# Tile splits ahead of the outputs, an earlier fold, and two units of the weight stream in one transfer

## What was changed

Four things are altered. The last `d_fold` of the differential attention comes behind half `end + 6`, not `end + FILL[-1]` (`end + 8`). In the stage of products with x, `y` of a half is placed behind the first of the two low splits made there, not ahead of both. From the first unit of `FA` 0 on, two units are one transfer of 2 MB with 16 KB for each partition, into pairs of slots that lie side by side; the pair is issued when both slots are free, and is waited for as a whole. And four units at the end are transferred in halves, not three. One of the slots of before (`roots`) and one more limited in time (`low`) take no unit of the paired part. The host lays the stream out in three arrays for this.

```diff
-LATE = 3
+LATE = 4
@@
+QUARTERS_AT, REST_AT = BASE_SLOTS + PLACE_OF.index("quarter0"), BASE_SLOTS + PLACE_OF.index("after_nsa")
+VD_AT = BASE_SLOTS + PLACE_OF.index("after_vd")
+
+PAIRED = [(0, 1), (2, 3), (4, 5), (QUARTERS_AT, QUARTERS_AT + 2), (QUARTERS_AT + 4, VD_AT), (VD_AT + 1, QUARTERS_AT + 1),
+          (QUARTERS_AT + 3, QUARTERS_AT + 5), (REST_AT, REST_AT + 1), (REST_AT + 2, REST_AT + 3)]
+FIRST_PAIRED = UNIT_NO[("FA", 0), 0]
@@ slots()
-    for u in range(UNITS):
+    for u in range(FIRST_PAIRED):
...
+    come = {slot: place for place, slot, until in free if until == HALVES}
+    for u in range(FIRST_PAIRED, UNITS, 2):
+        pair = min(PAIRED, key=lambda p: max(come[slot] for slot in p))
+        for i, slot in enumerate(pair):
+            of.append(slot)
+            before.append(held.get(slot))
+            held[slot] = u + i
+            come[slot] = DONE_AT[u + i]
@@ schedule()
-        fold_at = (CHUNK_AT[-2], end, end + 2, end + FILL[-1])[d]
+        fold_at = (CHUNK_AT[-2], end, end + 2, end + 6)[d]
@@
     for i in range(8):
         n = AT[("PX", i // 2), i % 2]
-        put(dve, n, "y", i)
+
         for q in range(2 * i + 2, min(2 * i + 4, 16)):
             put(act, n, "px_hi", q)
             put(dve, n, "px_lo", q)
+            if q % 2 == 0:
+                put(dve, n, "y", i)
+    put(dve, LAST["PX", 3], "y", 7)
@@ landed()
+            elif u in PAIR:
+                if part % 2 == 0:
+                    engine.wait_ge(pair_landed[PAIR[u]], 16 * PAIR_USE[u])
@@ SyncE
-            for u in range(4, UNITS - LATE):
+            for u in range(4, FIRST_PAIRED):
                 unit(u)
+            for u in range(FIRST_PAIRED, UNITS - LATE, 2):
+                slot_free(u)
+                slot_free(u + 1)
+                sp.dma_start(raw_pair[PAIR[u]][:, :], stream_pairs[(u - FIRST_PAIRED) // 2]).then_inc(pair_landed[PAIR[u]], 16)
             for u in range(UNITS - LATE, UNITS):
                 slot_free(u)
                 for part in range(2):
                     c = part * HALF
-                    sp.dma_start(raw[SLOT[u]][:, c:c + HALF], stream[u][:, c:c + HALF])\
+                    sp.dma_start(raw[SLOT[u]][:, c:c + HALF], stream_last[u - UNITS + LATE][:, c:c + HALF])\
                         .then_inc(late_landed[2 * (u - UNITS + LATE) + part], 16)
@@ own()
-                w = raw[SLOT[UNIT_NO[b, part // 2]]]
+                u = UNIT_NO[b, part // 2]
+                paired = FIRST_PAIRED <= u < UNITS - LATE
+                w, start = (raw_pair[PAIR[u]], (u - FIRST_PAIRED) % 2 * UNIT) if paired else (raw[SLOT[u]], 0)
```

More of the change, by code:

```diff
@@ L205 @@
 READ_BY = {name: max([DONE_AT[u] for u in range(UNITS) if SLOT[u] == BASE_SLOTS + i] + [PLACES[name][0]]) for i, name in enumerate(PLACE_OF)}
+PAIR = {u: next(n for n, p in enumerate(PAIRED) if SLOT[u] in p) for u in range(FIRST_PAIRED, UNITS)}
+PAIR_USE = {u: [PAIR[v] for v in range(FIRST_PAIRED, u + 1) if (v - u) % 2 == 0].count(PAIR[u]) for u in PAIR}
 USE = [SLOT[:u].count(SLOT[u]) + 1 for u in range(UNITS)]
@@ L380, in bucket_onehot, with build @@
     return (np.arange(BUCKETS + 1)[:, None] == row[None, :]).astype(np.float32)
-def build(nc, x_turned, own_turned, own_pairs, stream, cols_in, consts, w_gate, w2_in, table, onehot, final_gain, out):
+def build(nc, x_turned, own_turned, own_pairs, stream, stream_pairs, stream_last, cols_in, consts, w_gate, w2_in, table, onehot, final_gain, out):
     PE_AT, ACT_AT, DVE_AT, STEPS = schedule()
@@ L507, in build @@
         places += [R_H + 24 * KB + 8 * KB * n for n in range(2)]
+        raw_pair = [at(f"raw_pair{n}", [P, 2 * UNIT], places[p[0]]) for n, p in enumerate(PAIRED)]
+        assert all(places[p[1]] == places[p[0]] + 8 * KB for p in PAIRED)
         raw = [at(f"raw{n}", [P, UNIT], place) for n, place in enumerate(places)]
@@ L523, in build @@
         w_landed = [sem(f"w_landed{n}") for n in range(SLOTS)]
+        pair_landed = [sem(f"pair_landed{n}") for n in range(len(PAIRED))]
         half_landed, late_landed = sem("half_landed"), [sem(f"late_landed{n}") for n in range(2 * LATE)]
@@ L758, in own @@
                     for side in range(2):
-                        c = part % 2 * HALF + (2 * s + side) * wid
+                        c = start + part % 2 * HALF + (2 * s + side) * wid
                         t = mm(bank[side * OWN:(side + 1) * OWN, 0:wid], left, w[:, c:c + wid], start=kt == 0,
@@ L1583 @@
     shared = {
-        "x_turned": turned_rows(x), "stream": np.stack([data[b][u] for b, u in ORDER]),
+        "x_turned": turned_rows(x), "stream": np.stack([data[b][u] for b, u in ORDER[:FIRST_PAIRED]]),
+        "stream_pairs": np.stack([np.concatenate([data[b][u], data[b][u + 1]], axis=1) for b, u in ORDER[FIRST_PAIRED:UNITS - LATE:2]]),
+        "stream_last": np.stack([data[b][u] for b, u in ORDER[UNITS - LATE:]]),
         "cols_in": np.concatenate(vectors).T, "consts": np.stack([eye, two], axis=1),
```

## The computation

```
h = rms_norm(x, norm_mix_g)                    # x: 512 x 2048
(q_n, kc, vc, ksl, vsl, kw, vw, g_n, q_d, k_d, v_d, g_m) = split(h @ w_in)
o_nsa = nsa_mixer(q_n, compress_blocks(kc), compress_blocks(vc), ksl, vsl, kw, vw, sigmoid(g_n))
a     = softmax(q1 k1^T) - lam * softmax(q2 k2^T)   # 4 heads, k from k_d
o_d   = rms_norm(a @ v_d, head_gain) * (1 - lam_init)
g_a, g_b = split(sigmoid(g_m))
x = x + (g_a * (o_nsa @ w_up_nsa) + g_b * (o_d @ w_up_diff)) @ w_out
h = rms_norm(x, norm_ff_g)
a, b = split(h @ w_ff_in)                      # 2048 x 11264
x = x + (silu(a) * b) @ w_ff_out               # 5632 x 2048
out = rms_norm(x, norm_final_g)
```

## The kernel as it stood

| | |
|---|---|
| median of 3 runs | 872.62 us (872.48 to 872.63) |
| the profiled execution | 873.9 us, span of its slowest core 872.0 us |
| spans of the 8 cores | 861.5 to 872.0 us |
| TensorE busy | 709.4 us (81%) |
| VectorE, ScalarE busy | 143.5 us (16%), 131.2 us (15%) |
| moved by DMA | 274.08 MB, mean 314 GB/s |
| transfers of whole units | 248 of 1,024 KB, 32.2 us from issue to landing (median) |
| transfers of half units | 8 of 512 KB, 24.5 us |

### One profiled run, no edit

The page is one execution under the profiler, slowest core; times in us unless marked ns, Lnnn a source line. Parts: engine busy times, 40 slices in busy tenths (PEclk is TensorE's granted clock), DMA queues, the critical chain, the costliest instruction groups (busy, mean ns, idle before and its releaser), DMA issues.

```text
span 872.0 us, 7958 instructions; the slowest of 8 cores (861.5 to 872.0 us)
## 1 busy us (share of the span) xinstructions
PE 709.4 (81%) x3462; PEld 349.7 (40%) x3462; DVE 143.5 (16%) x254; ACT 131.2 (15%) x219; POOL 8.4 (1%) x18
## 2 busy tenths in 40 slices
PE   6999999999999999989998666666656666756665
PEld 5776676665445656577332111111111132111111
DVE  3866112210112221533100000000000000000001
ACT  3732111101112332223101000000000000001000
POOL 1000000000000000000000000000000000000000
PEclk9999999999999999999999999999999999999999
DMA  8937999999999999999999999999999999999994
GB/s 274 335 118 249 308 335 342 313 297 290 303 337 342 311 277 338 335 330 280 314 342 340 333 341 339 337 332 337 336 335 337 334 333 334 337 333 342 333 333 155
DMA packets 39570, 274.08 MB, mean 314 GB/s; under 512 B 4643, under 2 KB 4643, under 8 KB 7408
## 3 DMA queue, kind: packets, MB, share of 16 engines
q1 hardware_dynamic: 38304, 269.56, 92.9%
q0 software_dynamic: 1232, 4.01, 2.0%
HBM read 272.98 MB, written 0.58 MB: 314 GB/s over the span
## 4 chain that ended last, share of the span: by engine, by line
PE 49%; DMA 47%; DVE 2%; SPq 1%; ACT 1%; issue 0%; DVEq 0%
DMA raw<-in_stream 45%; PE ob L760 17%; PE acc L711 13%; PE acc L914 5%; PE acc L806 3%; DMA x_t<-in_x_turned 2%; PE ob L790 2%; PE ob L775 2%; PE acc L823 1%; PE misc L967 1%; PE ob L901 1%; PE tw L938 1%; DVE w_lo L1378 1%; DVE y L1418 1%; PE tw L878 0%; PE tw L953 0%
## 5 line engine op out<-in xcount | busy, mean ns | idle before, releaser
L760 PE MATMUL ob<-raw,h_t 128*64 128x512 f32 (+1 forms) x768 | 172.9, 576 | 95.6 <-DMA raw<-in_stream 95.6
L760 PEld LDWEIGHTS ob<-raw,h_t 128*64 128x64 f32 x768 | 49.8, 138 | 214.2 <-DMA raw<-in_stream 137.5
L760 PE MATMUL ob<-raw,f_t 128*64 128x512 f32 x352 | 87.2, 616 | 46.8 <-DMA raw<-in_stream 46.7
L760 PE MATMUL ob<-raw,x_own 128*64 128x512 f32 x384 | 87.2, 598 | 0.0
L760 PEld LDWEIGHTS ob<-raw,f_t 128*64 128x64 f32 x352 | 21.9, 139 | 111.1 <-DMA raw<-in_stream 84.4
L711 PE MATMUL acc<-h_hi,w_lo 128*128 128x512 f32 x128 | 51.6, 403 | 5.8 <-DVE h_lo L1245 5.8
L711 PE MATMUL acc<-h_hi,w_hi 128*128 128x512 f32 x128 | 50.4, 394 | 0.0
L711 PE MATMUL acc<-h_lo,w_hi 128*128 128x512 f32 x128 | 50.4, 393 | 0.0
L1477 DVE SCALAR_TENSOR_TENSOR tw_in<-ob,ff_rstd,silu 128x512 f32<-128x512 f32 (+1 forms) x6 | 4.2, 706 | 262.5 <-PE ob L760 262.5
L760 PEld LDWEIGHTS ob<-raw,x_own 128*64 128x64 f32 x384 | 25.6, 136 | 46.6 <-issue 46.4
L1238 DVE TENSOR_TENSOR w_lo<-raw,w_hi 128x1024 fp32r<-128x1024 f32 x24 | 28.8, 1219 | 55.2 <-ACT w_hi L1006 55.2
(11 more groups left out here) (193 smaller groups left out, 652.7 us busy)
## 6 DMA issues: line engine op xcount, KB each, us to landing
raw<-in_stream SPq DMA_DIRECT2D x248, 1024.0 KB, 32.2
raw<-in_stream SPq DMA_DIRECT2D x8, 512.0 KB, 24.5
x_t<-in_x_turned SPq DMA_DIRECT2D x3, 1024.0 KB, 18.3
bias<-bias_d POOLq DMA_DIRECT2D x4, 512.0 KB, 10.3
x_t<-in_x_turned SPq DMA_DIRECT2D x2, 256.0 KB, 9.0
x_t<-in_x_turned SPq DMA_DIRECT2D x1, 512.0 KB, 10.7
x_own<-in_own_turned SPq DMA_DIRECT2D x1, 512.0 KB, 26.5
x<-in_own_pairs POOLq DMA_DIRECT2D x1, 512.0 KB, 9.9
```

Of the source, the lines that this page charges most:

```text
L760: t = mm(bank[side * OWN:(side + 1) * OWN, 0:wid], left, w[:, c:c + wid], start=kt == 0, stop=kt == KT_OF.get(b[0], KT) - 1)
```

## A guess before measuring

The prediction took TensorE to bound the kernel up to 461.65 us and the weight stream from 464.57 us on. 872.6 - 3 + 0.5 - 0.8 gave about 869.3 us; likeliest 869.6 us, range 866.0 to 874.0 us.

## On the chip

The kernel now needs 0.72% less time.

The changed kernel took 867.11 us (median of 4 runs, 866.9 to 867.91) against 872.62 us before: 5.5 us less, a ratio of 0.9928 with a 95% interval of 0.9906 to 0.995 (the two medians alone give 0.9937). Further runs of the same pair on two chips gave 0.9923 (0.9901 to 0.9944) and 0.9943 (0.9926 to 0.996). The profiled execution took 867.91 us, with a span of 866.0 us on its slowest core, core 0; before, the slowest was core 5, so small differences between the two pages can be differences between cores. Such a mean still differs between executions: three profiles of the changed kernel have 339.0, 339.9 and 339.5 GB/s in 440 to 840 us.

What follows compares the result with a forecast made beforehand.

Steps and rivals of the forecast that it cites:

- That the stream sets the end, and not TensorE: From 464.57 us the weight stream bounds; DMA share is 1.00 in 500 to 840 us, so last bytes set the end.
- y off the chain, and the fold: Products with x: seven gaps each 0.69 us shorter, perhaps no 1.3 us `a_lo` wait; TensorE leaves up to 5.4 us sooner.
- What the stream wins back, 3 us: 380 to 420 us: about 3 of 5 us lost there return, since buffers still come free more slowly than they fill.
- Waits for pairs of slots, 0.5 us given back: Paired part of the stream: a pair waits for two buffers and fewer circulate afterwards, costing 0.5 us.
- The rate, 0.8 us: Stream over 400 us: 16 KB rows instead of 8 KB give 0.2%, 0.8 us less; the least certain term.
- The fourth late unit, nothing: End of the stream: the fourth late unit keeps half-sized steps there and costs nothing visible.
- The way to the other side: Long rows and paired waits make the stream uneven: 1% rate loss over 400 us, 4 us, ending near 875.5 us; slower 0.13.

## Looking back

### Why the forecast of 869.6 us held, and which term was too small

**The main cause.** The kernel went from 872.62 to 867.11 us by two gains in a weight stream that is never idle from 440 us on. The first: TensorE frees the buffers of the stream sooner in the stage of products with x, so that a dip in the stream's rate at 400 to 420 us is gone. With only the new order of fold, split and `y` (the scaling of a product on VectorE) the kernel took 2.1 us less than before. The second: the transfers of two units at a time. With only these the kernel took 2.8 us less; with both changes, 6.7 us less on the same chip (0.9923, 0.9901 to 0.9944). Of the second gain a good part is the row of 16 KB: with pairs in the same slots and one 2 MB transfer each, but of 8 KB rows, the kernel took 870.9 us where the changed one took 867.8 beside it. With two 1 MB transfers of 8 KB rows for each pair it took 868.7 us, against 867.1.

**That the stream sets the end, and not TensorE: right.** TensorE left the stage of products with x 5.8 us sooner in the mean of the cores (at 399.4 us instead of 405.2), and the new order that does this, run alone, moved the end by 2.1 us. A kernel whose TensorE is done 6 us sooner with a stage and waits for the stream from 428 us on gains only the transfers it had lost.

**y off the chain, and the fold: right, and a little more than forecast.** With `y` placed behind the split that the next product waits for, and the last fold earlier, TensorE was to leave the stage up to 5.4 us sooner. Measured were 5.8 us in the mean of the cores, and 6.4 us between the two slowest cores (399.71 us instead of 406.11). The step from one product to the next fell from 4.58 to 4.07 us and has no idle time left in it, which makes 3.0 us from the second product on. The first step took 4.5 us before on seven cores and 3.06 after, and the wait for `a_lo` ahead of the first product is gone (it starts 1.1 us sooner in the mean of the cores). On the slowest core before it took 6.0 us: there the first product itself took 4.64 us, at a granted clock of 0.94 in 350 to 380 us, where the other seven cores needed 3.13 to 3.15 us at 1.00. The kernel with the paired transfers and the old order shows the same slow first product on three of its eight cores, and four profiles with the new order show it on none; whether the new order prevents it was not tested.

**What the stream wins back, 3 us: right in kind, somewhat too large.** The whole stretch of 380 to 420 us was read as short of transfers; it was the half from 400 to 420 us. There the mean of the cores went from 295 to 335 GB/s, which is 0.8 MB or 2.4 us, and the order alone measured 2.1 us. Nearly all of it came back, not three fifths: with the new steps of 4.07 us the dip vanished. It had been said that buffers would still come free more slowly than they fill, and that did not come.

**Waits for pairs of slots, 0.5 us given back: right only where the products are slow.** A pair waits for two buffers, and this was to cost 0.5 us. With the paired transfers and the old order 420 to 440 us fell from 326 to 315 GB/s, about 0.6 us. With the new order it stands at 327 (the same view of the eight cores), as before the change, so the term is near zero there. This may be one reason that the parts together gain more (6.7 us) than their sum of 4.9 us; the intervals are too wide to say more of the 1.8 us between.

**The rate, 0.8 us: the term that was mis-sized.** Rows of 16 KB were to make the stream faster by 0.2%. The argument was that the half units at the end, with rows of 4 KB, ran at about 330 GB/s, hardly below the rate of the 8 KB rows, and that the time of a packet could therefore not matter much; 0.2% was put down. Those were 3 MB, from about 845 us on, with slices between 257 and 381 GB/s, too rough for a difference of half a per cent that counts over 400 us. In 440 to 840 us, in the mean of the eight cores, the four profiles with 16 KB rows (two of them in later runs of the changed kernel, one with pairs alone) ran at 339.0, 339.9, 340.5 and 339.5 GB/s, and five with 8 KB rows at 338.5, 337.3, 338.0, 337.7 and 337.5. 339.7 against 337.8 is 0.57%, and over 400 us that is 2.3 us, in line with the 3.1 and 1.6 us by which the two kernels with pairs of 8 KB rows lay above the changed one. With 2.4 and 2.3 us, and nothing given back, the sum is 4.7 us, or 867.9 us; 867.11 was measured.

Two cautions belong to these rates. The two profiles of the main comparison differ by only 0.5 GB/s (338.5 and 339.0), which is 0.6 us and would not have contradicted the forecast. And two more profiles with 8 KB rows, in a set of runs in which nearly every execution had a lowered clock early on, stand at 339.1 and 340.0 GB/s, inside the range of the 16 KB rows. So the gain of the row is shown by runs that lay side by side on one chip, and not by the rate as such.

The forecast of 869.6 us was 3.0 us under the kernel before and 5.5 us were measured; the time stayed within the forecast's range of 866.0 to 874.0 us. Its errors partly cancelled: 3 us won back where 2.1 were measured, against 0.8 us for a rate that brought about 2.3 and 0.5 us given back that were not lost.

By the nine rates, as an estimate, an engine needs 388.0 ns for a packet of 8 KB (8,192 B x 16 engines / 337.8 GB/s) and 771.7 ns for one of 16 KB, 4.3 ns less than for two of the short ones. It would fit a small fixed time per packet, but no run here separates the engine's share from the memory's.

The Trainium skill, "DMA: Bandwidth & Descriptors", section "Why small descriptors are slow (HBM only)", puts a fixed overhead of about 3 cycles on each packet, beside one cycle for 32 bytes. By that rule 8 KB take 259 cycles and 16 KB 515, an estimate of 0.58% for the longer row, and the nine profiles come near it (0.57%; 0.53% and 0.56% between kernels beside each other, 339.5 against 337.7 and 339.9 against 338.0). The two profiles with 8 KB rows at 339.1 and 340.0 GB/s do not follow from it, so this agreement may be chance in part. The Trainium skill, "Perfetto Trace Analysis", section "DMA Optimizations", says that larger DMAs saturate the memory better and gives steps from 2 KB to 4 KB or 8 KB as examples; here the step from 8 to 16 KB still paid, and making the transfer larger without the longer row did not reach the changed kernel.

**The fourth late unit, nothing: right.** With the new order and four late units but no pairs the kernel took 871.7 us, ratio 0.9988 (0.9974 to 1.0003) to the kernel before; with the new order and three late units the ratio was 0.9976 (0.9961 to 0.9991), on another chip.

**The way to the other side did not come.** Long rows and paired waits were to make the stream lose 1% of its rate; the DMA share stayed at 1.00 and the rate did not fall. The 875.5 us given for this way were also added up wrongly: with the forecast's own terms, 872.6 - 3 + 0.5 + 4, it ends at 874.1 us.

**What stays open.** Whether pairs bring something besides the long row. On one chip the new order took 871.5 us without pairs, 868.7 with pairs of 8 KB rows and 867.1 with 16 KB rows; on the other, 871.7 (with the fourth late unit), 870.9 and 867.8. So the row's share is 1.6 and 3.1 us, and that of the pairing 2.8 and 0.8 us. Pairs of 8 KB rows had ratios of 0.9951 (two transfers of 1 MB, 0.9932 to 0.997) and 0.9978 (one of 2 MB, 0.9966 to 0.999) to the kernel before, and the order without pairs 0.9976 (0.9961 to 0.9991) on one chip and 0.9988 (0.9974 to 1.0003, with the fourth late unit) on the other; the intervals overlap. What raised the rate of the streams with 8 KB rows to 339.1 and 340.0 GB/s in one set of runs is open too. The fold and the place of `y` were not timed apart.

### What to carry to other kernels

In a stage that a stream of weights bounds, work taken off TensorE's path is worth only the transfers it wins back: look for the stretches in which the stream's rate dips, count the missing bytes there and divide by the full rate. Put what the next product needs ahead of what only the one after it needs. When the DMA share is 1.00 for hundreds of microseconds, try longer rows even if they are already 8 KB; half a per cent of the rate is 2 us here. A short stretch of other rows is too noisy to judge it by, and even the mean of all cores over 400 us differed by 2.5 GB/s between two profiles of one kernel, so time the two row lengths beside each other.

### What the runs showed of the hardware that was not expected

- The time of a kernel with a saturated stream still depended on the row at 8 KB: with pairs of units in one 2 MB transfer each, rows of 16 KB took 867.8 us and rows of 8 KB 870.9 us. In these two the stream ran at 339.5 and 337.7 GB/s, and in nine profiles at 339.7 (16 KB) and 337.8 (8 KB) in the mean, while half as many transfers of 8 KB rows left it there (337.7 GB/s with 2 MB each, 338.0 with 1 MB).
- A saturated stream of one and the same kernel ran at 337.5 GB/s in one set of runs and at 340.0 in another, in which TensorE's clock had been lowered early on. The reason is open.
- Each transfer over all 128 partitions brought 16 packets under 512 B beside its rows: 63 transfers fewer had 1,008 of them fewer (3,635 instead of 4,643).
- TensorE's granted clock fell when its waits came in fewer and longer pieces. In 440 to 840 us it was 0.99 on the slowest core with single units and 0.82 to 0.91 with pairs, at 2 MB a wait, with 8 KB and 16 KB rows alike; its busy time rose from 264 us before to 278 and 308 us in this stretch. Where the granted clock was 1.00, TensorE worked for 1.94 us of a 3.1 us step before the change, and for 3.65 us of a 6.2 us step after it. It cost nothing that can be seen here, since TensorE still waited for the stream; what it costs in a stage near TensorE's limit no run shows.
- In one set of runs nearly every execution, with the change or without, took 16 us more; the two profiles of it show a granted clock of 0.81 in 60 to 150 us, and the next set did not show it. A slow TensorE early in the kernel moved the end of this stream-bound kernel too: the stream ran at 237 GB/s instead of 298 in 60 to 150 us, presumably because slots came free later. It also hid most of what was to be compared.
